# Two 512-token window units ahead of the small gates and batch 0, with four early buffers for streamed weights

## The chip, the cores and the metric

The kernel runs on all 8 cores of one Trainium2 chip. Each core computes 64 of the 512 tokens and reads what it needs of earlier tokens itself; the cores exchange nothing. A time is the device time of the slowest core in microseconds. The engines are called PE (TensorE, matmuls), ACT (ScalarE), DVE (VectorE), POOL (GpSimd) and SP (SyncE, which issues nearly all DMAs here).

## The reference

One layer of a hybrid decoder in float32: RMSNorm, one input projection `w_in` whose columns feed four token mixers and four branch gates, a lift and a gated sum of the branches, an output projection, and a gated MLP with a convolution, each with a residual.

```python
xn = rmsnorm(x, mix_norm_g[l])
p = xn @ w_in[l]
(aq, ak, av, ao, ai, af, bb, bc, bx, cz, cxbc, cdt,
 sq, sk, sv, gates) = jnp.split(p, SPLIT_POINTS, axis=-1)
...
g = jax.nn.sigmoid(gates.reshape(Bn, S, N_BRANCH, D_MODEL))
merged = jnp.einsum('bsid,bsid->bsd', g, lifted)
x = x + merged @ w_out[l]
x = x + conv_glu_mlp(rmsnorm(x, ffn_norm_g[l]), w_up[l], ffn_conv_w[l], ffn_conv_b[l], w_down[l])
```

The mixers need some columns of `p` for all 512 tokens up to the core's last (the channels `cxbc` that go through the four-tap convolution, the keys `ak` and `sk`), others for the core's own tokens alone (the gates, the queries). Of the small columns `ai`, `af` and `cdt` all tokens are needed again.

## The kernel before, in words

**Two kinds of work on the input projection.** A window unit (`window(s)`, s = 0 to 11) multiplies 128 columns of `w_in` with all 512 tokens: 24 matmuls into a bank P0 or P1. A batch (`batch(b)`, b = 0 to 14) multiplies 512 columns with the core's own 66 or 70 tokens: four units of weights, 24 matmuls into O0 or O1. The small gates (`g_small`) are 16 matmuls with all tokens. PE's order is written out: window 0, the small gates, then slots 0 to 14, each with its batch, some small work (at slot 0 the sums for the root of the own tokens, `n0`; at slot 1, between the second and the third unit, `key_roots`; at slot 2 the logits of the small gates; at slot 5 a spread of rows), and window s + 1.

**Float32 in three products.** Each unit of weights (512 KB, [128, 1024]) lands in a raw slot and is cut in two: ACT copies it to a rounded high half `w_hi` (`hi_until`), DVE subtracts to make the low half `w_lo` (`lo_until`), and PE does high x high, low x high and high x low. There are 5 places for halves (`PARTS`), so the halves of a unit wait until the unit five before it has been multiplied. `hi_until(n)` and `lo_until(n)` go on to the n-th unit of the stream; `lead(u)` says how far they may go ahead of the use of u: the unit itself and five more.

**The stream.** SP issues all weights in the order `ORDER`, one unit after the other, and waits ahead of a unit until the low half of the slot's earlier unit is made. The planner `ring_slots` gives each unit the slot that comes free first: at first the 5 slots of the ring, later also 8 over `xn_hi` and `xn_lo` and 4 more. Before, unit 0 is window 0, units 1 to 4 are batch 0, 5 is window 1, 6 to 9 are batch 1, 10 is window 2, 11 to 14 batch 2, 15 window 3, and so on by fives. In between SP issues the input: `x_win` and `xo_raw` ahead of unit 1, the constants ahead of unit 5, the four blocks of `keys` (all tokens by rows, 512 KB each) ahead of units 6 to 9.

**Roots.** The normalisation is applied behind the products. `r_tok` (own tokens) comes from squares that PE sums behind batch 0 (L609, L610) and ACT takes the root of (L906). Behind it in ACT's order stand the squares of the four key blocks (`key_squares`, L897) and their root `r_key` (L915, L916); DVE makes `r_diag` of it (L1226), PE sums it in `key_roots` (L523), and DVE copies that to `r_win` (L1252), by which each window's result is scaled (`window_scaled`, L1233).

**Convolution.** Windows 0 to 5 go through four taps: DVE scales the bank (`conv_scaled`), ACT makes the first product (`conv_tap`, L929), DVE adds three more (`conv_taps`, L1179). Slot 1 does it for windows 0 and 1, slots 2 to 5 for one each. In both engines these stand at the slot's beginning, ahead of its halves of weights:

```python
hi_until(5)
act.wait_ge(S["g_small"], 1)
...
hi_until(6)
act.wait_ge(S["cst_loaded"], 16)
act.wait_ge(S["n0_sum"], 1)
...
for s in range(SLOTS):
    if s == 1:
        conv_tap(0)
...
    hi_until(lead(batch_units(b)[2]))
```

Of the kernel before, what the change touches and what calls it, by code (L numbers as in the profile page):

```python
# [16 lines left out]
P = 128  # L17
# [56 lines left out]

RING, EXTRA, SPARE, PARTS, DOWN_PARTS = 5, 8, 4, 5, 4

# [14 lines left out]
def slot_units(s):  # L91

    return batch_units(s) + ([("win", s + 1)] if s + 1 < WINDOWS else []) + ([("value", n) for n in range(4)] if s == 13 else [])

# [9 lines left out]
def mixer_order():  # L104

    order = [("win", 0)] + [u for s in range(SLOTS) for u in slot_units(s)]
    order += [("lift", n, q) for n in range(2) for q in range(2)]
    order += [("value", n) for n in range(4, 8)]
    order += [("lift", n, q) for n in range(2, 8) for q in range(2)]
    return order + [("out", e, q) for e, q in OUT_ORDER]  # L110
# [37 lines left out]
SPARE_TO = UNIT[("up", 0, 0)]  # L148


def ring_slots():

    slot, before, count, need = [], [], [], []
    last = {r: (-RING - PARTS, 0) for r in range(RING)}
    last.update({RING + r: (LAST_WINDOW, 0) for r in range(EXTRA)})
    last.update({RING + EXTRA + r: (LAST_BATCH, 0) for r in range(SPARE)})

    def comes_free(r):


        n, times = last[r]
        return n - PARTS if times and ORDER[n] not in WHOLE else n

    for n in range(len(ORDER)):
        free = [r for r in last if last[r][0] < n and (r < RING + EXTRA or n < SPARE_TO)]
        r = min(free, key=comes_free)
        slot.append(r)
        before.append(last[r][0] if last[r][1] else -1)
        need.append(max(last[r][0], need[-1] if need else -1))
        count.append(last[r][1] + 1)  # L170
        last[r] = (n, last[r][1] + 1)
    return slot, before, count, need
# [51 lines left out]
def build(nc, w_stream, w_small, x_win, x_keys, x_own, x_tok, vecs, rows, final, consts, out_tok):  # L224
# [61 lines left out]
    ct = m.put("ct", [P, C_GROUPS, OWN])  # L286
    skip = m.put("skip", [P, 4, OWN])
    cbm = m.put("cbm", [P, C_GROUPS, SC])
    SPARE_ROOM = m.at
# [65 lines left out]
    raw_spare = nc.alloc_sbuf_tensor_at("raw_spare", [P, SPARE, 1024], F32, offset=OWN_ROOM)  # L355
    assert OWN_ROOM + SPARE * 4096 <= SPARE_ROOM

    g = Map(OWN_ROOM)
# [25 lines left out]

    names = [f"raw{r}" for r in range(RING + EXTRA + SPARE)] + [b + "_read" for b in BANKS] + [f"{x}{n}" for x in ("xw", "xk") for n in range(4)]
    names += """rows_turned xo_loaded ws_loaded cst_loaded vec_loaded row_loaded tok_loaded final_loaded act_own
# [11 lines left out]
    def raw_of(u):  # L398

        n = UNIT[u]  # L400
        r = RING_SLOT[n]
        if r < RING:
            place = raw[:, r, :]
        elif r < RING + EXTRA:
            place = raw_more[:, r - RING, :]
        else:
            place = raw_spare[:, r - RING - EXTRA, :]
        return place, S[f"raw{r}"], 16 * RING_COUNT[n]
# [26 lines left out]
    def _(sp):  # L435
# [6 lines left out]
        for n, u in enumerate(ORDER):  # L442
            if n == 1:
                for q in range(4):
                    x_part(q)
                sp.dma_start(xo_raw[:], x_own).then_inc(S["xo_loaded"], 16)
            if u == ("win", 1):
                sp.dma_start(cst[:], consts).then_inc(S["cst_loaded"], 16)
            if n in (6, 7, 8, 9):
                key_part(n - 6)  # L450
            if RING_BEFORE[n] >= 0:

                before = ORDER[RING_BEFORE[n]]
                if before in WHOLE:
                    sp.wait_ge(S["split_used"], USED[before])
                else:
                    sp.wait_ge(*low_made(before))
            elif RING_SLOT[n] >= RING + EXTRA:

                sp.wait_ge(S["split_used"], USED[ORDER[LAST_BATCH]])  # L460
                sp.wait_ge(S["c_y_made"], 1)
            elif RING_SLOT[n] >= RING:

                sp.wait_ge(S["split_used"], USED[ORDER[LAST_WINDOW]])
# [18 lines left out]
    def _(pe):  # L483
# [99 lines left out]

        window(0)
        ps = take("g_small")
        pe.wait_ge(S["ws_split"], 1)
# [5 lines left out]
        for s in range(SLOTS):  # L592
# [144 lines left out]
            if s == 13:  # L737
# [4 lines left out]
                values(ps, 0)  # L742
            if s + 1 < WINDOWS:
                window(s + 1)
# [87 lines left out]
    def _(act):  # L832
# [51 lines left out]
        for k in range(KD):  # L884
            x_high(k)
        act.wait_ge(S["xo_loaded"], 16)
        act.activation(sq_o[:], xo_raw[:], ACT.Square).then_inc(S["n0_sq"], 1)
# [53 lines left out]

        for s in range(SLOTS):
            if s == 1:
                conv_tap(0)
# [213 lines left out]
    def _(dve):  # L1158
# [47 lines left out]
        for k in range(KD):  # L1206
            x_low(k)
        dve.wait_ge(S["xo_loaded"], 16)
        dve.tensor_tensor(xo[:], xo_raw[:], vec[:, V_MIX:V_MIX + KD].unsqueeze(2).to_broadcast([P, KD, REACH]), ALU.mult)\
# [39 lines left out]
        for s in range(SLOTS):  # L1249
# [5 lines left out]
            if 1 <= s <= 5:  # L1255
                conv_scaled(s)
            elif AK0 <= s < DK0:
                window_scaled(s, ak[:, s - AK0, :])
            elif DK0 <= s < WINDOWS:
                window_scaled(s, dk[:, s - DK0, :])  # L1260
            if s == 1:
                conv_taps(0)
# [435 lines left out]
```

## Time and profile before

| | |
|---|---|
| time, median of 3 runs | 415.4 us (414.9 to 415.97) |
| the profiled execution: its own time, span of its slowest core (7) | 415.83 us, 413.9 us |
| PE busy, weight loads | 370.1 us (89%), 241.8 us (58%) |
| DVE busy, ACT busy | 260.6 us (63%), 234.3 us (57%) |
| halves of weights: DVE low, ACT high, slots of the ring alone | 85 x 1220 ns, 85 x 1051 ns |
| DMA | 95.43 MB, mean 231 GB/s |

The page has the span in 40 slices of 10.3 us. A digit is the busy share of a slice in tenths, PEclk the clock that PE was granted in tenths of 2.4 GHz, DMA the share of the 16 DMA engines:

```profile
PE   0992859999999999999999989999999999999852
...
DVE  2651686779979766278265331376448698978582
ACT  3655546676997354736576273141377477556652
...
PEclk9998669999899999999999999999999999999976
DMA  7996634675447766337993893896959999999601
```

PE is the busiest engine over the whole span, and a busy PE is not PE at its peak: its matmuls overlap. The slices in which PE is idle are few, and where they lie and what PE waits for there is told by the timelines.

### The profile page before, as it was taken

What the parts mean: (1) busy time and instruction counts of PE and PEld (TensorE: products, weight loads), DVE (VectorE), ACT (ScalarE), POOL (GpSimd) and SP (SyncE); (2) the same over time, 40 slices, a digit from 0 to 9 for tenths busy, and PEclk for the clock granted to TensorE, in tenths of its full rate; (3) what the DMA queues carried; (4) which work ended last, traced back from release to release, by engine and by line L of the source; (5) the groups of instructions that cost most, each with busy time, mean ns of one, the idle gap of its engine ahead of it and who ended that gap; (6) DMA issues with size and microseconds to landing.
All of it is one profiled execution on the core that took longest, in us unless ns stands there. A gap on an engine that the chain in (4) does not pass through costs nothing. (4 is left out here: it accounts for less than half of the span.)

```text
span 413.9 us, 4707 instructions; the slowest of 8 cores (406.4 to 413.9 us)
## 1 busy us (share of the span) xinstructions
PE 370.1 (89%) x1689; PEld 241.8 (58%) x1689; DVE 260.6 (63%) x421; ACT 234.3 (57%) x352; POOL 2.5 (1%) x8
## 2 busy tenths in 40 slices
PE   0992859999999999999999989999999999999852
PEld 0562446777767877777787766844444455545431
DVE  2651686779979766278265331376448698978582
ACT  3655546676997354736576273141377477556652
POOL 1000000000000000000000000000000000000000
PEclk9998669999899999999999999999999999999976
DMA  7996634675447766337993893896959999999601
GB/s 215 311 326 209 204 97 162 251 251 203 154 153 248 260 190 204 117 99 251 310 338 119 242 327 128 263 297 253 303 183 303 318 342 330 344 304 337 247 0 25
DMA packets 26486, 95.43 MB, mean 231 GB/s; under 512 B 3006, under 2 KB 3150, under 8 KB 26464
## 3 DMA queue, kind: packets, MB, share of 16 engines
q1 hardware_dynamic: 26080, 94.39, 69.1%
q0 software_dynamic: 240, 0.61, 0.6%
q8 instruction: 13, 0.21, 0.2%
q10 hardware_dynamic: 144, 0.14, 0.1%
q14 instruction: 9, 0.07, 0.1%
HBM read 94.86 MB, written 0.26 MB: 230 GB/s over the span
## 5 line engine op out<-in xcount | busy, mean ns | idle before, releaser
L1174 DVE TENSOR_TENSOR w_lo<-raw,w_hi 128x1024 fp32r<-128x1024 f32 x85 | 100.9, 1220 | 36.7 <-ACT w_hi L865 36.4
L865 ACT ACTIVATE w_hi<-raw 128x1024 fp32r<-128x1024 f32 x85 | 87.1, 1051 | 24.8 <-PE ps_P L543 6.8
L543 PE MATMUL ps_P<-xn_hi,w_hi 128*128 128x512 f32 x96 | 41.0, 427 | 17.6 <-DVE xn_lo L1202 11.0
L514 PE MATMUL ps_O<-w_hi,xo_hi 128*66 128x512 f32 (+1 forms) x120 | 49.0, 408 | 8.5 <-DVE w_lo L1174 8.5
L514 PE MATMUL ps_O<-w_lo,xo_hi 128*66 128x512 f32 (+1 forms) x120 | 48.1, 401 | 0.0
L514 PE MATMUL ps_O<-w_hi,xo_lo 128*66 128x512 f32 (+1 forms) x120 | 48.0, 400 | 0.0
L543 PE MATMUL ps_P<-xn_hi,w_lo 128*128 128x512 f32 x96 | 39.6, 412 | 0.0
L543 PE MATMUL ps_P<-xn_lo,w_hi 128*128 128x512 f32 x96 | 39.3, 409 | 0.0
L543 PEld LDWEIGHTS ps_P<-xn_hi,w_hi 128*128 128x128 f32 x96 | 19.1, 199 | 24.2 <-issue 17.9
L514 PEld LDWEIGHTS ps_O<-w_hi,xo_hi 128*66 128x66 f32 (+1 forms) x120 | 16.8, 140 | 20.1 <-issue 9.1
L503 PE MATMUL ps_P<-raw_more,x_whole 128*66 128x512 f32 x60 | 28.2, 592 | 0.0
L865 ACT ACTIVATE w_hi<-raw_more 128x1024 fp32r<-128x1024 f32 x19 | 20.1, 1058 | 13.7 <-DMA raw_more<-w_stream 8.3
L822 PE MATMUL ps_M<-down_hi,h_parts 128*128 128x512 f32 x44 | 20.0, 454 | 8.5 <-DVE h_parts L1542 5.8
L1114 ACT ACTIVATE f_cv<-ps_O,vec 128x64 f32<-128x64 f32 x44 | 14.2, 403 | 20.9 <-PE ps_O L766 20.8
L1174 DVE TENSOR_TENSOR w_lo<-raw_more,w_hi 128x1024 fp32r<-128x1024 f32 x19 | 23.1, 1215 | 3.5 <-ACT w_hi L865 3.3
L514 PEld LDWEIGHTS ps_O<-w_lo,xo_hi 128*66 128x66 f32 (+1 forms) x120 | 16.8, 140 | 11.6 <-issue 0.8
L839 ACT ACT_TABLE_LOAD x17 | 21.8, 1283 | 2.9 <-DVE d_w L1423 1.4
L514 PEld LDWEIGHTS ps_O<-w_hi,xo_lo 128*66 128x66 f32 (+1 forms) x120 | 16.8, 140 | 11.0 <-issue 0.9
L543 PEld LDWEIGHTS ps_P<-xn_lo,w_hi 128*128 128x128 f32 x96 | 19.3, 201 | 4.4
L514 PE MATMUL ps_P<-w_hi,x_hi 128*66 128x512 f32 x44 | 21.8, 497 | 0.0
L543 PEld LDWEIGHTS ps_P<-xn_hi,w_lo 128*128 128x128 f32 x96 | 19.3, 201 | 3.5
L1179 DVE SCALAR_TENSOR_TENSOR f_cv<-ps_O,vec,f_cv 128x64 f32<-128x64 f32 x88 | 18.8, 276 | 0.4
(267 smaller groups left out, 584.4 us busy)
## 6 DMA issues: line engine op xcount, KB each, us to landing
raw<-w_stream SPq DMA_DIRECT2D x106, 512.0 KB, 6.2
raw_more<-w_stream SPq DMA_DIRECT2D x60, 512.0 KB, 10.2
xw<-x_win SPq DMA_DIRECT2D x4, 512.0 KB, 11.0
keys<-x_keys SPq DMA_DIRECT2D x4, 512.0 KB, 12.0
raw_spare<-w_stream SPq DMA_DIRECT2D x4, 512.0 KB, 12.2
cst<-consts SPq DMA_DIRECT2D x1, 497.5 KB, 16.5
xo_raw<-x_own SPq DMA_DIRECT2D x1, 280.0 KB, 12.8
x_own_tok<-x_tok POOLq DMA_DIRECT2D x1, 264.0 KB, 7.5
```

Source lines behind the costliest of these rows:

```text
L503: ins = pe.matmul(ps[0:x.shape[-1], :], x[:, k, :], w[:, k * T:k * T + T], start=(first and k == 0), stop=(last and k == 1))
L514: ins = pe.matmul(ps[0:x.shape[-1], :], x[:, k0 + k, :], w[:, c], start=(first and k == 0 and q == 0), stop=(last and k == 1 and q == 2))
L543: ins = pe.matmul(ps[:, :], w[:, c], x[:, k, :], start=(k == 0 and q == 0), stop=(k == KD - 1 and q == 2))
L822: ins = pe.matmul(ps[:, :], h_parts[:, f, :], w[:, e * T:e * T + T], start=(f == 0 and q == 0), stop=(f == NFF - 1 and q == 1), skip_group ...
L839: act.preload_act_table_set(name)
L865: act.activation(parts_of(u)[0], place, ACT.Copy).then_inc(S["hi_made"], 1)
L1114: act.activation(f_cv[:, t % 2, n, :], ps_of(f"up_turn{t}")[:, n * OWN + HALO:(n + 1) * OWN], ACT.Identity, bias=tap_of(t, n, 3), scale=ta ...
L1174: dve.tensor_tensor(parts_of(u)[1], raw_of(u)[0], parts_of(u)[0].bitcast(F32), ALU.subtract)\
L1179: return dve.scalar_tensor_tensor(out=out, in0=x, scalar=w, in1=out, op0=ALU.mult, op1=ALU.add)
```

## The change

The stream and PE's order begin with windows 0 and 1, then come the small gates and batch 0, then batch 1 and window 2, and from there on everything as before: slot 0 has no window any more. Units 2 to 5 are now batch 0; units 6 and up are as before. Four more raw slots (`raw_early`, over `cbm` and the tiles behind it, which are written later) take units 5 to 8, once each, so unit 9 is the first for which SP waits. `xo_raw` is issued ahead of unit 2 and the constants ahead of unit 6. ACT and DVE make the halves of units 0 and 1 first (`hi_until(2)`, `lo_until(2)`), and in the slots 1 to 5 they make the halves that the slot's window has set free ahead of the convolution's taps (in slot 1 there are none). `LATE` is 0.

```diff
-RING, EXTRA, SPARE, PARTS, DOWN_PARTS = 5, 8, 4, 5, 4
+RING, EXTRA, SPARE, EARLY, LATE, PARTS, DOWN_PARTS = 5, 8, 4, 4, 0, 5, 4
...
-    return batch_units(s) + ([("win", s + 1)] if s + 1 < WINDOWS else []) + ([("value", n) for n in range(4)] if s == 13 else [])
+    return batch_units(s) + ([("win", s + 1)] if 1 <= s < WINDOWS - 1 else []) + ([("value", n) for n in range(4)] if s == 13 else [])
...
-    order = [("win", 0)] + [u for s in range(SLOTS) for u in slot_units(s)]
+    order = [("win", 0), ("win", 1)] + [u for s in range(SLOTS) for u in slot_units(s)]
     order += [("lift", n, q) for n in range(2) for q in range(2)]
...
+LATE_FROM, EARLY_TO = UNIT[("lift", 0, 0)], UNIT[("win", 2)]
+
+
+EARLY_0 = RING + EXTRA + SPARE
+
...
     last.update({RING + EXTRA + r: (LAST_BATCH, 0) for r in range(SPARE)})
+    last.update({EARLY_0 + r: (-RING - PARTS, 0) for r in range(EARLY)})
+    last.update({EARLY_0 + EARLY + r: (LATE_FROM, 0) for r in range(LATE)})
...
+    def fits(r, n):
+        if r < RING + EXTRA or r >= EARLY_0 + EARLY:
+            return True
+        return n < SPARE_TO if r < EARLY_0 else n < EARLY_TO and last[r][1] == 0
+
     for n in range(len(ORDER)):
-        free = [r for r in last if last[r][0] < n and (r < RING + EXTRA or n < SPARE_TO)]
+        free = [r for r in last if last[r][0] < n and fits(r, n)]
         r = min(free, key=comes_free)
...
     skip = m.put("skip", [P, 4, OWN])
+    CB_ROOM = m.at
     cbm = m.put("cbm", [P, C_GROUPS, SC])
...
     assert OWN_ROOM + SPARE * 4096 <= SPARE_ROOM
+    raw_early = nc.alloc_sbuf_tensor_at("raw_early", [P, EARLY, 1024], F32, offset=CB_ROOM)
+    assert CB_ROOM + EARLY * 4096 <= m.at
...
             place = raw_more[:, r - RING, :]
+        elif r < EARLY_0:
+            place = raw_spare[:, r - RING - EXTRA, :]
         else:
-            place = raw_spare[:, r - RING - EXTRA, :]
+            place = raw_early[:, r - EARLY_0, :]
         return place, S[f"raw{r}"], 16 * RING_COUNT[n]
...
                     x_part(q)
+            if n == 2:
                 sp.dma_start(xo_raw[:], x_own).then_inc(S["xo_loaded"], 16)
-            if u == ("win", 1):
+            if n == 6:
                 sp.dma_start(cst[:], consts).then_inc(S["cst_loaded"], 16)
...
                     sp.wait_ge(*low_made(before))
-            elif RING_SLOT[n] >= RING + EXTRA:
+            elif RING + EXTRA <= RING_SLOT[n] < EARLY_0:
 
                 sp.wait_ge(S["split_used"], USED[ORDER[LAST_BATCH]])
                 sp.wait_ge(S["c_y_made"], 1)
-            elif RING_SLOT[n] >= RING:
+            elif RING <= RING_SLOT[n] < RING + EXTRA:
...
         window(0)
+        window(1)
         ps = take("g_small")
...
                 values(ps, 0)
-            if s + 1 < WINDOWS:
+            if 1 <= s < WINDOWS - 1:
                 window(s + 1)
...
             x_high(k)
+        hi_until(2)
         act.wait_ge(S["xo_loaded"], 16)
...
         for s in range(SLOTS):
+            if 1 <= s <= 5:
+                hi_until(lead(("win", s)))
             if s == 1:
...
             x_low(k)
+        lo_until(2)
         dve.wait_ge(S["xo_loaded"], 16)
...
                 window_scaled(s, dk[:, s - DK0, :])
+            if 1 <= s <= 5:
+                lo_until(lead(("win", s)))
             if s == 1:
```

## Rows read from the trace of the kernel before

**Rows 1.** The cores: us from first to last instruction, mean granted clock.

```profile
core 0: 412.1 us, clock 0.963
...
core 7: 413.9 us, clock 0.962
```

**Rows 2.** Timeline, TensorE, core 7: start us, us, engine, line, operation [idle before <-releaser].

```profile
18.20 0.39 PE L543 MATMUL ps_P<-xn_lo,w_hi 128*128 128x512 f32 x1
...
28.27 0.50 PE L543 MATMUL ps_P<-xn_hi,w_hi 128*128 128x512 f32 x1 [0.23 <-DVE w_lo L1174]
...
41.99 0.66 PE L514 MATMUL ps_O<-w_hi,xo_hi 128*66 128x512 f32 x1 [7.94 <-DVE w_lo L1174]
...
50.83 0.39 PE L514 MATMUL ps_O<-w_lo,xo_hi 128*66 128x512 f32 x1
...
56.62 0.76 PE L543 MATMUL ps_P<-xn_hi,w_hi 128*128 128x512 f32 x1 [5.40 <-DVE w_lo L1174]
...
64.17 0.40 PE L543 MATMUL ps_P<-xn_lo,w_hi 128*128 128x512 f32 x1
```

**Rows 3.** Timeline, ScalarE, core 7.

```profile
15.38 1.34 ACT L882 ACTIVATE xn_hi<-xw,vec 128x512 fp32r<-128x512 f32 x2 [0.47 <-DMA xw<-x_win]
...
28.14 0.41 ACT L906 ACTIVATE r_tok<-ps_M,cst 70x1 f32<-70x1 f32 x2 [1.17 <-PE ps_M L610]
...
28.90 1.06 ACT L897 ACTIVATE sq_k<-keys 128x1024 f32<-128x1024 f32 x1
...
37.92 1.06 ACT L897 ACTIVATE sq_k<-keys 128x1024 f32<-128x1024 f32 x1 [2.63 <-DMA keys<-x_keys]
...
38.89 0.19 ACT L897 ACTIVATION_READ_ACCUMULATOR sq_k<-keys 128x1 f32 x1
...
39.55 2.93 ACT L865 ACTIVATE w_hi<-raw 128x1024 fp32r<-128x1024 f32 x3
...
44.38 1.04 ACT L865 ACTIVATE w_hi<-raw 128x1024 fp32r<-128x1024 f32 x1
...
51.37 3.88 ACT L865 ACTIVATE w_hi<-raw 128x1024 fp32r<-128x1024 f32 x4
```

**Rows 4.** Timeline, VectorE, core 7.

```profile
39.67 0.88 DVE L1226 TENSOR_SCALAR r_diag<-cst,r_key 128x128 f32<-128x128 f32 x4 [11.46 <-ACT r_key L916]
...
49.22 1.29 DVE L1233 TENSOR_TENSOR vr<-ps_P,r_win 128x512 f32<-128x512 f32 x2
...
50.79 4.55 DVE L1179 SCALAR_TENSOR_TENSOR xs<-vr,vec,xs 128x511 f32<-128x511 f32 x6 [0.29 <-ACT xs L929]
...
55.26 5.76 DVE L1174 TENSOR_TENSOR w_lo<-raw,w_hi 128x1024 fp32r<-128x1024 f32 x5
...
64.67 0.69 DVE L1233 TENSOR_TENSOR vr<-ps_P,r_win 128x512 f32<-128x512 f32 x1 [3.65 <-PE ps_P L543]
...
66.24 2.32 DVE L1179 SCALAR_TENSOR_TENSOR xs<-vr,vec,xs 128x511 f32<-128x511 f32 x3 [0.88 <-ACT xs L929]
...
89.14 0.69 DVE L1233 TENSOR_TENSOR vr<-ps_P,r_win 128x512 f32<-128x512 f32 x1 [0.42 <-PE ps_P L543]
```

**Rows 5.** Stretches, core 7: us, busy by engine, PEclk, DMA share, GB/s.

```profile
20.00:30.00 10.00, 9.77 (x46) 5.96 (x44) 6.44 (x8) 6.64 (x11) 0.00 (x0) 1.00 1.00 323
...
55.00:56.00 1.00, 0.00 (x0) 0.00 (x0) 1.00 (x2) 1.00 (x3) 0.00 (x0) 0.50 0.00 0
```

**Rows 6.** Timeline, core 0: the same wait and the last square.

```profile
41.94 0.66 PE L514 MATMUL ps_O<-w_hi,xo_hi 128*66 128x512 f32 x1 [7.39 <-DVE w_lo L1174]
...
37.88 1.06 ACT L897 ACTIVATE sq_k<-keys 128x1024 f32<-128x1024 f32 x1 [2.59 <-DMA keys<-x_keys]
```

**Rows 7.** Timeline, core 7: ScalarE and TensorE around batch 6.

```profile
108.77 0.64 ACT L1019 ACTIVATE rest_bc<-ps_M 128x264 f32<-128x264 f32 x2
...
118.22 1.04 ACT L865 ACTIVATE w_hi<-raw 128x1024 fp32r<-128x1024 f32 x1
...
120.58 0.45 PE L514 MATMUL ps_O<-w_hi,xo_hi 128*66 128x512 f32 x1 [0.56 <-DVE w_lo L1174]
```

More of the change, by code:

```diff
@@ L383, in tiles_of @@
         return PS[bank][:, 0:n * width].rearrange("p (n w) -> p n w", w=width)
-    names = [f"raw{r}" for r in range(RING + EXTRA + SPARE)] + [b + "_read" for b in BANKS] + [f"{x}{n}" for x in ("xw", "xk") for n in range(4)]
+    names = [f"raw{r}" for r in range(EARLY_0 + EARLY + LATE)] + [b + "_read" for b in BANKS] + [f"{x}{n}" for x in ("xw", "xk") for n in range(4)]
     names += """rows_turned xo_loaded ws_loaded cst_loaded vec_loaded row_loaded tok_loaded final_loaded act_own
```

## The prediction

> **What bounds the kernel now.** I read the page first (its figures stand in the table above). TensorE (PE) is busy for 370.1 of 413.9 us, and its 40 slices are 8 tenths or more everywhere but in the first, the fourth, the sixth and the last two. The change works in the first 62 us, which are six slices, so I went there, to the timelines of PE, of ScalarE (ACT) and of VectorE (DVE) side by side. PE finishes window 0 at 18.4 (its last matmul starts at 18.20), batch 0 with its small sums at 28.04 (28.27 less 0.23 idle) and window 1 at 34.05. Then it has two gaps: 7.94 us ahead of batch 1, which starts at 41.99, and 5.40 us ahead of window 2, which starts at 56.62 [rows 2]. Both wait for a low half of weights from DVE, for different reasons.
>
> The first gap: DVE makes no low half until it has made r_diag at 39.67, for which it waits 11.46 us on r_key [rows 4]. r_key needs the fourth square of keys, which starts at 37.92 since its data have only then arrived (2.63 us on a DMA) [rows 3]. The DMA engines are full at that time: share 1.00, 323 GB/s [rows 5]. So this gap ends when a fixed number of bytes has come in.
>
> The second gap: unit 10, window 2's weights, is prepared only after the convolution taps of slot 1. ACT makes its high half from 51.37 [rows 3], DVE runs six taps of 4.55 us from 50.79 and begins the low halves at 55.26 [rows 4]. The DMA engines are idle then (0 GB/s) and the clock is granted at 0.50, that is 1.2 GHz [rows 5]. The gap is paid twice: window 2 takes 56.62 to 64.4, or 7.8 us, where 24 such matmuls at 2.4 GHz, from 28.27 to the end of work at 41.99 - 7.94 = 34.05, take no more than 5.6 (their issue, 24 x 0.23) [rows 2].
>
> From window 2's end on, PE has only small waits, and what ends the kernel lies on PE's order. Core 0 starts batch 1 at 41.94 and ends 1.8 us before core 7, which starts at 41.99 [rows 1, 6]. A shift at 60 us should therefore reach the end nearly whole.
>
> **Part 1, window 1 moves ahead of the small gates and batch 0.** Nothing is added to PE; 24 matmuls (5.6 us) change place. Window 1's weights are now the second stream transfer, behind x_win. The last x_win tiles are taken up at 15.38 after a DMA wait [rows 3]; 512 KB at 323 GB/s [rows 5] is 1.6 us, so they land at about 17.0. The high half takes 1.05 and the low half 1.2 (3.88/4 a piece in a run, 1.04 alone; five low halves in 5.76) [rows 3, 4], which gives 19.4 with handovers. Window 0 ends at 18.4: a new gap of 1.0. ACT and DVE now make this piece ahead of xo and ws; those have cover, as PE wants them only 5.6 us later. Behind it the small gates and batch 0 follow with their old lengths and end 1.0 + 5.6 = 6.6 later.
>
> Now the cost. The root of batch 0 (r_tok, 28.14 now) needs batch 0's bank work on PE, and the four squares stand behind it in ACT's order. r_tok moves to 28.14 + 6.6 = 34.75. The first square follows 0.76 later (28.90), each takes 1.24 (37.92 to the end of its accumulator read at 39.08, and 0.08 to the next) [rows 3]. The fourth starts at 34.75 + 0.76 + 3 x 1.24 = 39.2, not at 37.92. **The first gap now ends by PE and ACT, not by the DMA, 1.3 us later.** Batch 1 starts at 43.3.
>
> **Part 2, four early raw slots.** Units 5 to 8 no longer wait behind a low half, so SP issues everything up to unit 8 and all four key blocks without stopping; the stream units ahead of the fourth key block are the same as before (0 to 8), so with engines already at 323 GB/s the block lands no sooner and no later, about 37.5. It has 1.7 us in hand under the new chain. Units 9 to 13 queue behind it; at 1.6 us each, unit 9 lands near 39, unit 10 near 41 and unit 13 near 46. I take nothing for this part by itself. What it buys is that unit 10 is there when part 3 wants it. The bounds are 0 and the 1.3 of part 1.
>
> **Part 3, unit 10 ahead of the taps.** With window 1 out of the way the preparation ahead of the gate of batch 0 reaches unit 9, and the piece behind that gate is unit 10, where it was unit 9 (44.38) [rows 3]. ACT: three pieces from 39.55 + 1.3 = 40.9, a fourth, then table and gate, then unit 10, so its high half starts at 44.4 + 1.3 + 1.0 = 46.7; the low half is ready at about 49.0. r_win and the first scaling come after it in DVE's order, at about 50.5 (49.22 + 1.3) [rows 4], so it delays nothing. Batch 1 ends at 51.06 + 1.3 = 52.4 [rows 2] and window 2 starts at once: **the gap of 5.4 is gone.** As PE does not stop and the clock is already at its upper level at 50.83 (0.39 us a matmul against 0.66 at 41.99) [rows 2], window 2 takes 5.6 and not 7.8: **another 2.2.** It ends at 58.0.
>
> What is late next is unit 11, batch 2's first. DVE's taps end at 55.26 + 0.1 + 1.3 = 56.6; 1.15 later (5.76/5) it is ready, at 57.8 against 58.0: cover 0.2 to 0.3. The next three come every 1.15 while PE takes 1.4 for each, so cover grows. DVE is then 3 us behind PE, where it used to be idle for 3.65 [rows 4]. From 64.67 to 89.14 it follows two slots of PE and has 0.42 to spare at the end [rows 4], so it keeps PE's pace and part 4 lets it win a little back in each slot. It is enough, since PE wants a piece of batch n only after 5 pieces of lead; my tightest later point is the last piece of batch 3, with about 1.6 of cover (an estimate, from the same row lengths laid end to end).
>
> **Part 4, one piece ahead of the tap in slots 2 to 5** (ACT and DVE). The same work in another order. It fills the wait of DVE for ACT's first tap product (0.88 in slot 2) [rows 4], worth up to 0.9 of DVE a slot and nothing on PE while PE is the bound. In the other direction ACT's tap product can be held by one piece, 1.05. Both ends go into the range; I take 0.
>
> **Part 5, what lies behind.** At batch 6 PE waits 0.56 for a piece made at the end of a long ACT chain, from 108.77 to 118.22 + 1.04 [rows 7]. That chain starts from PE's own spread matmuls, so it moves with PE.
>
> **Sum, core 7:** -5.4 - 2.2 + 1.3 = -6.3: span 407.6. For core 0 PE is done at 41.94 - 7.39 = 34.55, 0.5 later than core 7, with its fourth square at 37.88 [rows 6]: loss 1.85, gain 5.75, span 406.35 from 412.1 [rows 1]. Core 7 stays the slowest. The profiled execution's own time was 415.83, 1.9 over its span, so 409.5; the median of the three runs is 0.4 lower, 409.1. Runs in which a core that gains less is the slowest draw it up by some tenths: I say **409.3 us**.
>
> A rule that speaks against it: each of the matmuls in full flow starts 0.23 us after the last, and core 7's mean granted clock over the whole span is 0.962 with all eight cores at work [rows 1, 2]. The Trainium skill (TensorE: Matmul & The Clock Gate, Seeing it yourself) says that three cores of a die with dense matmuls bring the die to 13/16 of the clock. This kernel is dense on all cores for most of its length and its mean is well above that, so the trace doesn't bear it out here; by that rule the denser start would be no gain.
>
> **The rivals.**
> A, DVE becomes the bound after window 2. Its only idle time there was 3.65 us [rows 4], and PE can't gain more than that if unit 11 or the pieces behind it are late: 415.4 - 3.65 = 411.8. For it: cover of 0.2 us only. Against it: each piece costs DVE less than PE.
> B, less is lost ahead of batch 1, or a dip of clock elsewhere goes away: 0 in place of 1.3, 408.0; with another 0.5, 407.5.
> C, slower: unit 10 is still prepared behind the taps, since its data or its buffer isn't there at 46.7 when ACT asks for it. Then both parts of the second gap stay and the 1.3 is paid: 416.7. It decides when unit 10 lands after about 50, 9 us later than I have it; with the DMA engines at 0 GB/s by 55 [rows 5] they have the room. Against it: everything that SP waits for ahead of unit 10 is made by 19.4.
> D, window 1's weights don't land at 17.0 but share the engines with batch 0's four pieces and land at 17.0 + 4 x 1.6 = 23.4. Every us goes to batch 0 and r_tok: -6.3 + 6.4, no change, 415.5. Against it: x_win's tiles were taken up in turn by 15.38 with several transfers behind them.
> E, dense work draws the clock of a die down, for which the rule above stands. Each us at the lower of the two levels costs half a us, so some 13 us of it more than now take the whole 6.3, and it is slower from there; 25 us of it give 421.8. Against it: the clock has fallen in these 60 us only where PE stood idle.
>
> **How the numbers follow.** Forecast 0.68 (with a spread of about 1 us from the phases of the clock and the core that is slowest), A 0.13, B 0.08, C 0.05, D 0.05, E 0.01. Faster by over 0.3% (1.2 us, about what a measurement of this kernel can tell from no change): forecast, A and B, 0.89. Same: D, 0.05. Slower: C and E, 0.06. The range takes in B's 407.3 and A's 411.8 with 0.2 beyond it: 407.3 to 412.0.
>
> **What would show it.** Window 2's first matmul follows batch 1 with no wait and with 0.4 us a matmul; batch 1 starts at 43 to 44 after a fourth square that waits for no DMA; a wait of about 1 us between windows 0 and 1; batch 2's first matmul at about 58. A wait ahead of batch 2 would show A; a wait of 5 us ahead of window 2, C; a window 1 that starts after 20, D. I am wrong if the first gap grows by over 3 us, or if PE gets new waits in the slots 2 to 6.

## The result and the profile after

| | before | after |
|---|---|---|
| time, median of all 4 runs of each | 415.4 us | 411.59 us (409.72, 411.54, 411.63; one run at 460.08) |
| ratio of the times, 95% interval | | 0.9893 [0.9857, 0.9929] |
| profiled execution: own time | 415.83 us | 411.54 us |
| its spans: slowest core, mean of 8 cores | 413.9, 410.8 us | 409.6, 404.1 us |
| the same kernel again beside new runs of before, on another chip | | 409.92 us, 0.9846 [0.9777, 0.9915] |

The run of 460.08 us had one die at a lower clock; such runs are counted in the medians of this document and left out of its ratios. The forecast was 409.3 in 407.3 to 412.0, which is 0.985 of the kernel before. The kernel is faster, by 1.1% and so somewhat less than forecast; in the second measurement, whose interval is wide, by 1.5%.

First the cores of the profiled execution after (us, mean granted clock), beside [rows 1]:

```profile
core 6: 409.6 us, clock 0.964
core 7: 400.8 us, clock 0.979
die 0 (median of its cores): 403.7 us, clock 0.975
die 1 (median of its cores): 403.0 us, clock 0.975
```

The slowest core is another one. Core 7, slowest before, is the fastest now and 13.1 us shorter; core 6 was fast and is the slowest. So a comparison of one core with itself tells little here, and both core 7 (on which the prediction worked) and core 6 have to be read.

The page's slices after:

```profile
PE   0894799999989999999999999999999999997862
...
PEclk9999599999989999999999999999999999999976
DMA  7999429577447466157982993996779999999501
```

The two gaps of before, in the fourth and the sixth slice, are one now, in the fourth and fifth. The clock dips for it in the fifth slice, and once more in the twelfth, of which below.

TensorE's timeline of core 7 (start, us, operation, [idle before <- releaser]), which answers to [rows 2]:

```profile
18.63 0.49 PE L561 MATMUL ps_P<-xn_hi,w_hi 128*128 128x512 f32 x1 [0.38 <-DVE w_lo L1196]
...
42.43 0.66 PE L532 MATMUL ps_O<-w_hi,xo_hi 128*66 128x512 f32 x1 [8.65 <-DVE w_lo L1196]
...
50.33 0.39 PE L561 MATMUL ps_P<-xn_hi,w_hi 128*128 128x512 f32 x1
...
56.11 0.42 PE L532 MATMUL ps_O<-w_hi,xo_hi 128*66 128x512 f32 x1 [0.16 <-DVE w_lo L1196]
```

A small gap stands between windows 0 and 1, the gap ahead of batch 1 has grown from 7.94 to 8.65, and window 2 starts at 50.33 right behind batch 1, at 0.39 us a matmul, and not at 56.62 after 5.40. Batch 1 itself is shorter: 7.90 us from 42.43 to 50.33, where it was 9.23 (41.99 to 56.62 less 5.40). Batch 2 waits for 0.16.

ScalarE, same core, for [rows 3]:

```profile
33.88 0.41 ACT L926 ACTIVATE r_tok<-ps_M,cst 70x1 f32<-70x1 f32 x2 [4.24 <-PE ps_M L629]
...
38.36 1.06 ACT L917 ACTIVATE sq_k<-keys 128x1024 f32<-128x1024 f32 x1
...
45.76 1.05 ACT L884 ACTIVATE w_hi<-raw 128x1024 fp32r<-128x1024 f32 x1
```

VectorE, same core, for [rows 4]:

```profile
40.11 0.88 DVE L1249 TENSOR_SCALAR r_diag<-cst,r_key 128x128 f32<-128x128 f32 x4 [9.21 <-ACT r_key L936]
...
46.84 1.23 DVE L1196 TENSOR_TENSOR w_lo<-raw,w_hi 128x1024 fp32r<-128x1024 f32 x1 [1.15 <-ACT w_hi L884]
...
50.27 4.56 DVE L1201 SCALAR_TENSOR_TENSOR xs<-vr,vec,xs 128x511 f32<-128x511 f32 x6 [0.29 <-ACT xs L949]
```

The fourth square waits for no DMA any more: ACT runs root and squares in one chain from 33.88, and unit 10's halves (45.76, 46.84) are made ahead of the taps.

TensorE of core 6, the slowest now:

```profile
20.05 0.49 PE L561 MATMUL ps_P<-xn_hi,w_hi 128*128 128x512 f32 x1 [0.86 <-DVE w_lo L1196]
...
43.85 0.66 PE L532 MATMUL ps_O<-w_hi,xo_hi 128*66 128x512 f32 x1 [8.65 <-DVE w_lo L1196]
...
114.47 0.69 PE L532 MATMUL ps_O<-w_hi,xo_hi 128*66 128x512 f32 x1 [2.25 <-DVE w_lo L1196]
...
376.82 0.60 PE L841 MATMUL ps_M<-down_hi,h_parts 128*128 128x512 f32 x1 [2.07 <-DVE h_parts L1567]
```

Where the time went is best read from fixed places of PE's order. The table is worked out from TensorE's timelines of all eight cores; "last" is the core that is last at that place.

| first matmul of | before: mean, last | after: mean, last | change: mean, last |
|---|---|---|---|
| batch 1 | 40.7, 42.0 | 43.0, 43.9 | +2.3, +1.9 |
| window 2 | 55.0, 56.6 | 51.3, 52.8 | -3.7, -3.8 |
| batch 2 | 62.6, 64.4 | 56.95, 58.4 | -5.6, -6.0 |
| window 7 | 122.0, 123.8 | 115.9, 119.0 | -6.1, -4.8 |
| window 11 | 178.9, 180.8 | 172.9, 176.0 | -6.1, -4.8 |
| the first wait of the `down` products (L822, now L841) | 316.7, 319.8 | 310.5, 313.5 | -6.2, -6.3 |
| end | 410.8, 413.9 | 404.1, 409.6 | -6.7, -4.3 |

At `down` the last core is 6.3 us earlier, which is the sum of the forecast, though not by its terms, as will be seen. At windows 7 and 11 it has 4.8. The other 1.5 is a wait for ACT behind window 11 that core 7, the last one before, has (the row below) and core 6 after has not. Such a wait stands on single cores of both kernels (0.7 to 1.5 on three before, 0.7 and 1.3 on two after), so it is no gain of the change.

```profile
243.26 6.94 PE L563 MATMUL ps_P<-d_w,keys 128*128 128x264 f32 x30 [1.54 <-ACT z L939]
```

From there to the end the kernel before takes 92.8 to 96.6 us by core (mean 94.1) and this one 92.0 to 96.1 (mean 93.7): no cost of the change. But the core that was last at `down` had 94.1 before and has 96.1 now (the wait of 2.07 at 376.82 is part of it, and 15.4 us of this stretch pass at the lower clock, where core 7 before had 11.2), which takes 2.0 of 6.3 back.

### The profile page after: what moved, and what is told of

Its sections match the earlier page's. It is cut to its first block and busy times, and to the rows that moved or that the text cites. A ratio compares the mean times of both kernels' runs of the same rounds, so it can differ in the third digit from the quotient of the medians.

```text
span 409.6 us, 4707 instructions; the slowest of 8 cores (400.8 to 409.6 us)
## 1 busy us (share of the span) xinstructions
PE 368.9 (90%) x1689; PEld 241.9 (59%) x1689; DVE 260.3 (64%) x421; ACT 234.6 (57%) x352; POOL 2.5 (1%) x8
## 5 line engine op out<-in xcount | busy, mean ns | idle before, releaser
L1196 DVE TENSOR_TENSOR w_lo<-raw,w_hi 128x1024 fp32r<-128x1024 f32 x81 | 96.9, 1220 | 36.5 <-ACT w_hi L884 36.2
L884 ACT ACTIVATE w_hi<-raw 128x1024 fp32r<-128x1024 f32 x81 | 83.4, 1052 | 25.6 <-PE ps_P L561 7.7
L561 PE MATMUL ps_P<-xn_hi,w_hi 128*128 128x512 f32 x96 | 39.5, 411 | 13.1 <-DVE xn_lo L1224 11.1
L561 PE MATMUL ps_P<-xn_lo,w_hi 128*128 128x512 f32 x96 | 38.2, 398 | 0.0
L561 PE MATMUL ps_P<-xn_hi,w_lo 128*128 128x512 f32 x96 | 38.2, 398 | 0.0
L841 PE MATMUL ps_M<-down_hi,h_parts 128*128 128x512 f32 x44 | 20.9, 476 | 9.0 <-DVE h_parts L1567 6.9
L532 PEld LDWEIGHTS ps_O<-w_lo,xo_hi 128*66 128x66 f32 (+1 forms) x120 | 17.0, 142 | 11.8 <-issue 1.2
L841 PE MATMUL ps_M<-down_lo,h_parts 128*128 128x512 f32 x44 | 19.7, 447 | 0.0
## 6 DMA issues: line engine op xcount, KB each, us to landing
raw_more<-w_stream SPq DMA_DIRECT2D x60, 512.0 KB, 10.2
raw_spare<-w_stream SPq DMA_DIRECT2D x4, 512.0 KB, 11.8
```

The lines of the kernel that those rows point to most:

```text
L532: ins = pe.matmul(ps[0:x.shape[-1], :], x[:, k0 + k, :], w[:, c], start=(first and k == 0 and q == 0), stop=(last and k == 1 and q == 2))
L561: ins = pe.matmul(ps[:, :], w[:, c], x[:, k, :], start=(k == 0 and q == 0), stop=(k == KD - 1 and q == 2))
L841: ins = pe.matmul(ps[:, :], h_parts[:, f, :], w[:, e * T:e * T + T], start=(f == 0 and q == 0), stop=(f == NFF - 1 and q == 1), skip_group ...
L884: act.activation(parts_of(u)[0], place, ACT.Copy).then_inc(S["hi_made"], 1)
L1196: dve.tensor_tensor(parts_of(u)[1], raw_of(u)[0], parts_of(u)[0].bitcast(F32), ALU.subtract)\
```

## The experiments

**The same kernel again**, on another chip, beside other kernels.

> The changed kernel once more, unaltered, on the chip of the other runs of this call and with more rounds. By the spans of its first three runs a core is about 6 us shorter than before on average and the slowest of eight by about 4: ratio 0.987 to 0.992. Were the first measurement off, it would be at 0.985 or 0.995.

Measured: 409.92 us, 0.9846 [0.9777, 0.9915], spans 403.1 in the mean, 407.6 the longest. The gap ahead of batch 1 is again 8.65 on every core. At batch 6 five cores wait 1.45 to 1.48 and three don't. So the pattern of core 6 comes in other sizes and on other cores, and a single execution's slowest core is partly chance.

**The lines of part 4 alone, in the kernel before.** The prediction had priced them at 0 for the slots 2 to 5 of the changed kernel. In the kernel before they do one thing more: in slot 1, window 1 has set a place free, so unit 10 goes ahead of the six taps.

```diff
         for s in range(SLOTS):
+            if 1 <= s <= 5:
+                hi_until(lead(("win", s)))
             if s == 1:
                 conv_tap(0)
...
                 window_scaled(s, dk[:, s - DK0, :])
+            if 1 <= s <= 5:
+                lo_until(lead(("win", s)))
             if s == 1:
```

> The kernel before with the piece ahead of the taps alone (slots 1 to 5 of ScalarE and VectorE); stream, raw slots and TensorE's order are those of before. Theory 1 (the gap ahead of window 2 is there because its pieces stand behind slot 1's taps, nothing else): ScalarE makes unit 10's high half at 45.5, VectorE the low half behind the two scalings, at 50.5 to 51.7, so a gap of about 0.5 us is left of 5.4, window 2 runs at the upper clock, and as the fourth square still waits for its data, batch 1 isn't later. Gain 4.9 + 2.2 = 7.1: about 408.3 us, faster than the changed kernel's 411.6. Theory 2 (the move of window 1 and the early slots are what counts): the gap stays near 5 us and the time is 414.5 or more.

Measured: 405.94 us, 0.9808 [0.9772, 0.9845]; spans 400.6 in the mean, 402.8 the longest. TensorE of core 7:

```profile
41.17 0.66 PE L514 MATMUL ps_O<-w_hi,xo_hi 128*66 128x512 f32 x1 [7.22 <-DVE w_lo L1176]
50.46 0.47 PE L543 MATMUL ps_P<-xn_hi,w_hi 128*128 128x512 f32 x1 [0.58 <-DVE w_lo L1176]
```

and its VectorE:

```profile
49.10 1.22 DVE L1176 TENSOR_TENSOR w_lo<-raw,w_hi 128x1024 fp32r<-128x1024 f32 x1
50.23 4.55 DVE L1181 SCALAR_TENSOR_TENSOR xs<-vr,vec,xs 128x511 f32<-128x511 f32 x6
```

Unit 10's low half is one step of 1.22 us ahead of the six taps and no longer behind them, and the gap of 5.40 is 0.58. Four lines of order do what the prediction ascribed to the move of window 1, and batch 1 stays where the data allow it, at 40.3 in the mean. It gained more than expected (0.9808, where 408.3 beside the 415.4 of before was 0.983). Batch 2 starts at 54.9 in the mean, against 56.95 in the change, and the mean span is 400.6 against 404.1 and 403.1. The nearest comparison is the change without its early slots (further down), which ran beside the same runs of before: 0.9859 [0.9828, 0.9891], a mean span of 403.0, and batch 2 at 57.0. The two intervals overlap slightly, so the place in PE's order says it more clearly than the time: with the order mended, window 1's place costs 2.0 us more at batch 2 than it brings. What the pieces of the slots 2 to 5 give in this kernel, apart from the one in slot 1, was not separated.

**The change without part 4.**

```diff
         for s in range(SLOTS):
-            if 1 <= s <= 5:
-                hi_until(lead(("win", s)))
...
-            if 1 <= s <= 5:
-                lo_until(lead(("win", s)))
```

> The changed kernel without the piece ahead of the taps in the slots 1 to 5. Theory 1 (this part gives VectorE time where TensorE is the bound, so nothing): within 0.5 us of the changed kernel, 411 to 412, and no wait of TensorE over 0.5 us in the slots 2 to 5. Theory 2 (VectorE is close to being the bound after window 2, since the cover of batch 2's first unit was below zero by 0.16 to 0.20 us on three cores): waits of 1 us or more ahead of the batches 3 to 6, and 413 to 414.

Measured: 413.2 us, 0.9985 [0.9961, 1.0009]; spans 407.7 and 412.4. TensorE of core 1, its slowest in this execution:

```profile
66.97 0.77 PE L561 MATMUL ps_P<-xn_hi,w_hi 128*128 128x512 f32 x1 [1.63 <-DVE w_lo L1194]
...
117.91 0.69 PE L532 MATMUL ps_O<-w_hi,xo_hi 128*66 128x512 f32 x1 [2.13 <-DVE w_lo L1194]
```

VectorE of core 1 ahead of the first:

```profile
63.37 2.32 DVE L1199 SCALAR_TENSOR_TENSOR xs<-vr,vec,xs 128x511 f32<-128x511 f32 x3 [0.89 <-ACT xs L949]
65.61 4.62 DVE L1194 TENSOR_TENSOR w_lo<-raw,w_hi 128x1024 fp32r<-128x1024 f32 x4
```

Stretches of core 1 (us, busy by engine, granted clock, DMA share, GB/s):

```profile
60.00:64.00 4.00, 4.00 (x19) 2.32 (x17) 3.11 (x4) 1.48 (x2) 0.00 (x0) 1.00 0.83 257
64.00:68.00 4.00, 2.37 (x13) 1.84 (x12) 3.93 (x6) 3.17 (x4) 0.00 (x0) 0.82 0.76 278
68.00:72.00 4.00, 4.00 (x15) 3.24 (x14) 2.85 (x6) 3.13 (x8) 0.00 (x0) 0.75 0.92 268
```

The wait ahead of window 2 is gone here too, so the move of window 1 does remove the second gap by itself, as the prediction had it. But PE then waits 1.62 to 1.65 ahead of window 3 and 2.10 to 2.13 in batch 6, on all eight cores. Cores 1 to 5 run a stretch behind each of the two waits at the lower clock; cores 0, 6 and 7 do not, and wait 0.93 ahead of window 4 instead. This is core 0, at its wait and behind it:

```profile
63.84 0.47 PE L561 MATMUL ps_P<-xn_hi,w_hi 128*128 128x512 f32 x1 [1.62 <-DVE w_lo L1194]
...
64.00:68.00 4.00, 4.00 (x18) 3.30 (x18) 3.72 (x7) 2.03 (x3) 0.00 (x0) 1.00 0.74 233
```

DVE waits 0.89 for ACT's tap and runs three taps (2.32) before it makes the half that PE wants. In the mean window 3 starts at 65.5 and window 7 at 120.4, which is 1.9 and 4.5 later than in the change. The slots' order decides: without part 4 nothing measurable is left of the gain.

**Part 4 in slot 2 alone.**

```diff
-            if 1 <= s <= 5:
+            if s == 2:
                 hi_until(lead(("win", s)))
...
-            if 1 <= s <= 5:
+            if s == 2:
                 lo_until(lead(("win", s)))
```

> The changed kernel with the piece ahead of the taps in slot 2 alone. Without it in any slot, window 3 waited 1.6 us and batch 6 waited 2.1 us, each with a stretch at the lower clock behind it, ratio 0.9985. Theory 1 (VectorE trails TensorE since window 2 and each slot's order matters by itself): window 3's wait is gone and the wait at batch 6 stays near 2; 0.993 to 0.996. Theory 2 (slot 2 alone is what counts, and the wait at batch 6 is only its echo): both waits are gone and the ratio is that of the changed kernel.

Measured: 0.9976 [0.9881, 1.0071], spans 408.1 and 413.1. The wait ahead of window 3 is gone, and all eight cores have one of 1.61 to 2.89 ahead of window 4 (core 7):

```profile
76.62 0.47 PE L561 MATMUL ps_P<-xn_hi,w_hi 128*128 128x512 f32 x1 [1.62 <-DVE w_lo L1196]
```

In batch 6 four cores wait 2.12 to 2.16 and four 0.54 to 0.58. The order of each slot counts for itself; mending one hands the wait to the next. The ratio's interval is too wide for more than that.

**No early slots** (`EARLY` 0, so units 5 to 8 wait for a slot of the ring).

```diff
-RING, EXTRA, SPARE, EARLY, LATE, PARTS, DOWN_PARTS = 5, 8, 4, 4, 0, 5, 4
+RING, EXTRA, SPARE, EARLY, LATE, PARTS, DOWN_PARTS = 5, 8, 4, 0, 0, 5, 4
```

> The changed kernel with none of the four early raw slots: units 5 to 8 wait for a low half of the unit five before. Theory 1 (the DMA engines are full up to 37 us anyway, and the fourth square no longer waits for data): unit 10's transfer is issued behind unit 5's low half, at about 31, and still lands before 46; within 0.6 us of the changed kernel. Theory 2 (the early slots carry the gain): a key block or unit 5 comes late, batch 1 starts over 2 us later, and the time is 413.5 or more.

Measured: 408.12 us, 0.9859 [0.9828, 0.9891]; spans 403.0 and 406.2, gap of 8.65 on every core, batch 1 at 41.6 to 43.9. The time is lower than expected, but the ratio lies between the two of the change (0.9893 and 0.9846), and the mean span is 0.1 from that of the same kernel with early slots on its second chip. No gain of the early slots shows.

**Three squares of keys ahead of the root of the own tokens.** This tests that the first gap is now ACT's chain.

```diff
         hi_until(6)
+        for q in range(3):
+            key_squares(q)
         act.wait_ge(S["cst_loaded"], 16)
...
-        for q in range(NB):
+        for q in range(3, NB):
             key_squares(q)
```

> The changed kernel with the squares of the first three key blocks ahead of the root of the own tokens in ScalarE's order. Theory 1 (the gap ahead of batch 1 ends by the root behind batch 0 and four squares in a row): batch 1 starts when the fourth block's data and square allow, at 41 to 42 in place of 42.0 to 43.9, so 1.5 to 2.3 us are won: about 409.7 us against 411.6. Theory 2 (the gap is still set by the fourth block's DMA, or the slowest core's time by other things than its batch 1): no gain, 411.6, with a DMA wait of 2 us ahead of the fourth square.

Measured: 406.52 us, 0.9813 [0.9776, 0.9849]; spans 400.0 and 404.5. ScalarE of core 7:

```profile
34.51 1.06 ACT L917 ACTIVATE sq_k<-keys 128x1024 f32<-128x1024 f32 x1 [1.10 <-DMA keys<-x_keys]
...
37.12 1.06 ACT L917 ACTIVATE sq_k<-keys 128x1024 f32<-128x1024 f32 x1 [0.84 <-ACT r_tok L932]
```

The third square waits for a DMA again. The profile puts the wait of the fourth to `r_tok`, but on every core that square starts within 0.1 us of the landing of its block (37.0 on core 7), so its data end it too. The gap is 5.4 to 7.0 by core, batch 1 starts at 38.1 to 41.4, and more is won than expected. The chain was the bound, and with it out of the way the data are. **The same without early slots:**

> Three squares ahead of the own root, and no early slots. With the early slots this gave 0.9813, and the fourth square then waits for its data again. Theory 1 (the DMA engines are full up to 37 us whatever the slots, so the early slots do nothing): 0.981 to 0.983. Theory 2 (the early slots matter as soon as the fourth block's data end the gap): SP's waits hold the key blocks back, batch 1 starts 1 us or more later than with them, 0.985 or more.

It gave no ratio, so the same kernel was measured again:

> The kernel of e6 once more, three squares first and no early slots, since that one could not be timed. On its undisturbed die batch 1 started at 38.6 to 41.2, as with the early slots (39.4 to 41.4). If the early slots do nothing, 0.981 to 0.984, as e3 (0.9813); if they matter, 0.986 or more.

Measured: 407.65 us, 0.9794 [0.9756, 0.9832], gaps of 4.9 to 7.0. The intervals of this and of the kernel above overlap widely: no gain of the early slots shows here either.

**All key blocks in a row ahead of unit 6, all squares and `r_key` ahead of `r_tok`.**

```diff
-            if n in (6, 7, 8, 9):
-                key_part(n - 6)
+            if n == 6:
+                for q in range(4):
+                    key_part(q)
...
+        for q in range(NB):
+            key_squares(q)
+        act.wait_ge(S["n1_sq"], NB)
+        link(act.activation(r_key[:, 1, :], r_key[:, 0, :], ACT.Ln, bias=eps, scale=1.0 / D))
+        act.activation(r_key[:, 1, :], r_key[:, 1, :], ACT.Exp, scale=-0.5).then_inc(S["n1_rstd"], 1)
```

> The changed kernel with all four key blocks issued ahead of unit 6, and all four squares and their root ahead of the own root. Theory 1 (the gap ahead of batch 1 is squares plus data; with both early it ends by r_diag and unit 6's pieces): the fourth block lands at about 33, the squares run from 30 to 35.5, r_diag is made at about 37 and batch 1 starts near 39.5, 3 to 4 us earlier than in the changed kernel: 0.978 to 0.981. Theory 2 (units 6 to 9 come 5 us later for it, and batch 1 waits for its own weights): batch 1 starts at 40 to 41 with waits between its units, 0.981 to 0.985.

Measured: 404.49 us, 0.9746 [0.9684, 0.9807]; spans 399.5 and 401.6. TensorE of core 7:

```profile
38.04 0.66 PE L533 MATMUL ps_O<-w_hi,xo_hi 128*66 128x512 f32 x1 [4.31 <-DVE w_lo L1197]
```

and its ScalarE and VectorE:

```profile
29.50 1.04 ACT L918 ACTIVATE sq_k<-keys 128x1024 f32<-128x1024 f32 x1
...
34.96 0.87 DVE L1250 TENSOR_SCALAR r_diag<-cst,r_key 128x128 f32<-128x128 f32 x4 [4.11 <-ACT r_key L929]
```

8.65 has become 4.3 on every core, and both bounds of the first gap are moved. The key blocks' data no longer end it: no square waits for a DMA. The four squares are still in the chain that does, but the chain begins with them at 29.50 and no longer behind `r_tok` at 33.88. VectorE waits 4.11 for `r_key` and makes unit 6's low half behind `r_diag`.

**The halves for batch 6's last unit ahead of the spread's chain in slot 5.**

```diff
             if s == 5:
+                hi_until(lead(batch_units(b)[3]))
                 act.wait_ge(S["g_spread"], 1)
...
             if s == 5:
+                lo_until(lead(batch_units(s)[3]))
                 dve.wait_ge(S["g_spread"], 1)
```

> The changed kernel with slot 5's last piece (unit 34) made ahead of the spread's copies and exponentials, in ScalarE and VectorE. Theory 1 (with TensorE earlier, its wait at batch 6, 1.45 to 2.25 us on most cores, ends by the piece behind ScalarE's chain of 9.5 us, and takes clock with it): no wait at batch 6; 1 to 2 us less than the changed kernel, 0.981 to 0.985 against its 0.985 to 0.989. Theory 2 (the wait only takes the place of the stretch at the lower clock that follows the spread's small matmuls): the wait goes, the lower clock comes back at 102 to 106, and the time stays.

Measured: 407.7 us, 0.981 [0.9778, 0.9842]; spans 401.8 and 403.8; the gap ahead of batch 1 is 8.65 as in the change. No core waits in batch 6, and the longest span is 2.0 over the mean where it is 5.5 in the change. (Two cores wait 0.63 and 0.28 ahead of window 7.) The stretch at the lower clock that theory 2 expected back is there at 100 to 106 us on three cores (granted 0.72) and not on the five others (1.00). So the wait in batch 6 was on the path of some cores: the mean span falls by 1.3 to 2.3 against the two executions of the change, and the longest by 3.8 to 5.8. By the ratios the gain is sure against the first measurement of the change and not against the second.

**Batch 1 started ahead of the roots:** on top of the kernel with 4.3, key blocks 0 and 1 ahead of unit 6 and 2 and 3 ahead of unit 7, `hi_until(7)` between the squares, `hi_until(8)` ahead of `r_tok`, and `lo_until(7)` ahead of `r_diag`.

> As e4, but unit 6 between the second and the third key block, its halves between the squares, and its low half ahead of r_diag. Theory 1 (what was left of the first gap, 4.3 us, is r_diag and unit 6's pieces behind the roots, and the lower clock in batch 1 is the gap's second price): a gap of about 1 us, TensorE keeps its upper clock, batch 1 runs in 6 to 8 us with short waits for units 7 to 9 in place of 9.3; 3 to 5 us better than e4: 0.963 to 0.968. Theory 2 (the DMA engines bound this stretch, since unit 9 can't land before 39): no better than e4, 0.974, with the gap moved into batch 1.

Measured: 404.31 us, 0.9731 [0.9694, 0.9768]; spans 397.8 and 400.1. TensorE of core 7:

```profile
36.01 0.41 PE L533 MATMUL ps_O<-w_hi,xo_hi 128*66 128x512 f32 x1 [0.49 <-DVE w_lo L1200]
39.71 0.45 PE L533 MATMUL ps_O<-w_hi,xo_hi 128*66 128x512 f32 x1 [2.14 <-DVE w_lo L1200]
46.65 0.50 PE L562 MATMUL ps_P<-xn_hi,w_hi 128*128 128x512 f32 x1 [1.72 <-DVE vr L1260]
53.31 0.42 PE L533 MATMUL ps_O<-w_hi,xo_hi 128*66 128x512 f32 x1 [0.88 <-DVE w_lo L1200]
```

Less than was expected: by the ratios it can't be told from the kernel with 4.3. The wait of 4.31 is 0.49, but 2.14 comes inside batch 1, 1.72 ahead of window 2 on this core and three others (its bank is not yet read by DVE) and 0.88 ahead of batch 2. Batch 2 starts at 52.0 in the mean, 0.6 earlier than without the edit. Every releaser in these rows is DVE, yet until 44 us DVE itself waits for ACT:

```profile
34.64 1.23 DVE L1200 TENSOR_TENSOR w_lo<-raw_early,w_hi 128x1024 fp32r<-128x1024 f32 x1 [2.00 <-ACT w_hi L885]
...
37.49 0.87 DVE L1253 TENSOR_SCALAR r_diag<-cst,r_key 128x128 f32<-128x128 f32 x4 [1.62 <-ACT r_key L931]
...
44.04 1.23 DVE L1200 TENSOR_TENSOR w_lo<-raw,w_hi 128x1024 fp32r<-128x1024 f32 x1 [1.54 <-ACT w_hi L885]
```

ACT has no wait of its own from 29.84 to 44.0. Its squares, roots and high halves are the bound of batch 1 now, and neither DVE nor, as theory 2 had it, the DMA. Behind them come DVE's scaling and taps.

**The last two edits together.**

> e10 and e9 together. If their effects are apart (theory 1 of both) the ratio is 0.003 to 0.005 below that of e10; if TensorE's lead at batch 6 is gone to VectorE by then, it is that of e10.

Measured: **402.17 us, 0.9691 [0.9663, 0.9719]**, spans 396.9 and 401.0. It is the fastest of all, 12.6 us under the 414.8 of the kernel before beside it. The ratio is 0.004 below that of the kernel above, as expected for two effects that are apart, though the intervals overlap.

## Why the prediction was right, and where it was wrong

**The first gap: the mechanism is shown, its size is not as forecast.** "The first gap now ends by PE and ACT, not by the DMA" holds: the gap is 8.65 on all eight cores, where it was 6.24 to 7.94, no square waits for a DMA, and three squares moved ahead of `r_tok` bring the data's wait back. The size was worked out on core 7 (+1.3) and core 0 (+1.85), whose gaps were 7.94 and 7.39 before. Measured by the start of batch 1 it is +0.4 on core 7, +1.9 on core 0, +4.2 on core 6 (39.65 to 43.85) and +2.3 in the mean. Of the mean, 1.6 is the gap (7.0 to 8.65), and 0.7 that PE comes to it later. A gap that was set by each core's data has become one length for all, so the cores whose data came early in PE's course, and whose gap was short, lose most of it: 2.4 on core 1, 0.7 on core 7. On core 7 the new gap between the windows is 0.38 and not 1.0, and with it the chain begins at 33.88 and not at 34.75. The step that failed is the size of this term: it was taken from two cores with long gaps, and it depends on when each core's data land.

**The second gap: right.** 5.40 is gone on every core and window 2 runs at the upper clock. It takes 5.7 in the mean (51.28 to 56.95) and not 7.6. Batch 2's cover was 0.2 to 0.3 in the forecast; three cores wait 0.16 to 0.20 and the others don't. What the forecast left at its old length is batch 1: it takes 8.25 in the mean, where it took 8.9. At batch 2 the mean core is 5.6 earlier and the last one 6.0. Core 7, for which 6.3 was forecast, is 8.3 earlier: +0.4 at batch 1's start, -1.3 in batch 1, -5.4 for the gap and -2.0 in window 2.

**Part 4 taken at 0: wrong, the largest error.** The step said that the order in the slots 2 to 5 is worth up to 0.9 of DVE a slot "and nothing on PE while PE is the bound". Without part 4 PE waits 1.6 ahead of window 3 and 2.1 in batch 6 on every core, window 7 starts 4.5 us later than with it, and the kernel is at 0.9985. What is late is the one piece that PE wants next, since taps stand ahead of it. The forecast came out near only because the change contains part 4: the sum and the missing term don't show in one number. Nor did part 3's 1.6 of cover for the last piece of batch 3 hold on every core with part 4 in: core 0 waits 0.27 for it, at 74.67.

**Part 5, "it moves with PE": wrong.** In the kernel before the fourth unit of batch 6 waits 0.51 to 0.56 on every core. After, the wait is gone on six cores, on core 0 it is 0.59 and on core 6 2.25; in the second measurement 1.45 to 1.48 on five cores. Stretches around it, core 6 (us, busy by engine, granted clock, DMA share, GB/s):

```profile
100.00:106.00 6.00, 6.00 (x26) 4.69 (x26) 5.93 (x9) 5.97 (x8) 0.00 (x0) 1.00 0.69 208
106.00:114.00 8.00, 6.22 (x30) 3.84 (x29) 4.96 (x5) 7.77 (x13) 0.00 (x0) 1.00 0.33 133
114.00:118.00 4.00, 3.53 (x12) 2.37 (x13) 3.93 (x10) 4.00 (x5) 0.00 (x0) 0.57 0.41 131
```

and core 7:

```profile
100.00:106.00 6.00, 6.00 (x20) 4.74 (x20) 5.93 (x8) 5.92 (x9) 0.00 (x0) 0.72 0.85 266
106.00:114.00 8.00, 8.00 (x44) 5.34 (x44) 4.19 (x10) 7.99 (x11) 0.00 (x0) 1.00 0.20 62
```

Core 7's clock dips to 0.72 ahead of batch 6 and PE arrives late enough to find its weights. Core 6 has no dip, arrives earlier, waits 2.25 and has the low clock behind the wait. The chain did keep its length: from ACT's first step (`rest_bc`) to PE's matmul with that unit it is 11.8 us before (108.77 to 120.58) and 11.5 to 11.8 after, on every core. What did not stay is PE's own time in between: on core 6 it is 9.5, where it was 11.25 before. The forecast took that time as fixed, and it holds 1.7 us of lower clock that can stay away. Before, all eight cores have that dip, in the first execution after seven, in the second three; the five without it are the five that wait 1.45 to 1.48. With that chain passed by, no core waits there.

**"Core 7 stays the slowest": wrong.** It is the fastest now. At `down` the last core's shift is 6.3, and that it equals the forecast is luck: 1.5 of it is the wait for ACT that core 7 had before. In the mean it is 6.2, of which 5.6 stood at batch 2 and 0.6 came behind it, where the forecast had 0. The end gives 4.3 for the last core, since its remaining part is 96.1 us long and was 94.1. Those lengths scatter as much in the kernel before. What decides which core gets a long one was not tried.

**Part 2 at 0: right** as far as two pairs of kernels with and without early slots can tell, each measured on different chips beside its own runs of before.

**The rivals.** A, DVE as the bound, is there in the change in the size of 0.2 at batch 2 and 0.3 in batch 3, but it is what the change without part 4 shows. C and D didn't happen: no wait ahead of window 2, and window 1 starts 0.4 to 0.9 after window 0 ends on five cores and without a wait on three. E has the trace against it as before: the dies' median clock is 0.975, where it was 0.960 and 0.963, and from 60 to 100 us PE of core 6 works without a pause at 1.00. The rule of the Trainium skill (TensorE: Matmul & The Clock Gate, Seeing it yourself) would have 13/16 for a die with dense matmuls on three cores; no run compared here shows that.

**Its own signs of being wrong.** The first gap grew by less than 3 us on every core. But the other sign came: the slots 2 to 6 have new waits, 0.16 to 0.20 ahead of batch 2 on three cores, 0.27 in batch 3 on core 0, and 2.25 in batch 6 on core 6.

## What to carry to other kernels

Before a unit of work is moved past others to close a gap, read what stands directly ahead of the late step on the engine that makes it: here one 1.2 us step behind 4.6 us of taps was the gap, and swapping the two was worth more than the move. When a wait names an engine, ask what that engine waited for in its turn: with batch 1 started ahead of the roots, VectorE released PE at every wait, and inside batch 1 the bound was ScalarE. When an edit is priced at nothing because an engine has time in the sum, ask for the one piece that is wanted next and not for the total. And size a term that depends on arriving data on every core: the slowest core of one execution was the fastest of the next kernel.

## What was not expected of the hardware

A wait of 1.6 us in busy work can cost more than itself, and need not. In the change without part 4, core 1's clock is 0.82 at 64 to 68 us and 0.75 at 68 to 72 around a wait of 1.63, with 1.00 before. With the lower of the two levels at 0.50, the time at it is (1 - 0.82) x 4 x 2 = 1.4 and (1 - 0.75) x 4 x 2 = 2.0 us, 3.4 in all, and half of that, 1.7 us, is lost on top. Cores 2 to 5 of that execution have the same loss. Cores 0, 6 and 7 wait as long (1.62 to 1.64) and have 1.00 all through (the first matmul takes 0.47 us there and 0.77 on core 1). It is the same behind the waits of 2.1 in batch 6: 3.4 us at the lower level on cores 1 to 5, none on the three others. So the length of the wait doesn't decide it; what does, no run here shows. The same accounting over 30 to 200 us gives 17.1 to 20.5 us at the lower level per core before and 10.2 to 13.7 after.

The dip can also come without a wait: at 100 to 106 us core 7 is busy for 6.00 of 6.00 us and granted 0.72, behind the spread's matmuls, while core 6 in the same stretch of the same execution is granted 1.00.
